# Five square output products: block products in place of plain ones, with the sums of weights formed elsewhere

## The chip, the core and the metric

The kernel runs on one core of a Trainium2 chip, in float32, and computes the whole forward pass of a small model in one program. The metric is the device time of one execution in microseconds. The granted clock of TensorE, as the records show it, has a mean of 0.997 of full speed over the span.

## What is computed

256 tokens of width 1024 go through a first block (a gated feed-forward network; a mixer of three kinds of attention with three gated branches and an output product `w_out`; a second feed-forward network), each with an RMS norm ahead of it and a residual add behind it, and then through two layers of a second block:

```python
for l in range(DEPTH_2):
    h = x @ w_in[l]
    ...
    mix = jnp.concatenate([o_a, o_b], axis=-1) @ w_out[l]
    x = layer_norm(DEEPNORM_ALPHA * x + mix, ln1_g[l], ln1_b[l])
    xa = memory_cross_attn(x, memn, xa_wq[l], xa_wkv[l], xa_wo[l])   # ends with o @ xa_wo[l]
    x = layer_norm(DEEPNORM_ALPHA * x + xa, ln2_g[l], ln2_b[l])
    f = conv_ffn(x, ffn_w_up[l], ffn_conv_w[l], ffn_conv_b[l], ffn_w_down[l])
    x = layer_norm(DEEPNORM_ALPHA * x + f, ln3_g[l], ln3_b[l])
```

The five square output products are `w_out` of the first block and `w_out[l]` and `xa_wo[l]` of the two layers: each takes 256 x 1024 activations times 1024 x 1024 weights and is added to the residual, and a norm follows.

## The kernel before, in words

**Tiles.** The 256 tokens are two tiles of 128 rows. Activations for a product lie turned in XT: 8 chunks of 128 features on the partitions, 256 tokens each. TensorE turns a tile in two batches of four transposes (L997), ScalarE copies them from PSUM (L1444). Weights come in panels of 2 MB; SP loads them into a ring of four slots, each load behind `panel_done` of the panel four before.

**Block products.** Most of the large products, but not the five, are computed in a 2 x 2 split by Strassen's scheme in Winograd's form: seven block products in place of eight, numbered 1 to 7 in the code. Each needs sums of blocks: of weights (`weight_sums`, L1928 to L1946: three VectorE operations of 128 x 1024 per panel at L1939, L1941 and L1943, and a fourth, at L1946 on VectorE for some forms, those in the list `FOURTH_ON_VECTOR`, or else on GpSimd in `fourth_sums`, L631), of activations (`act_sums`, L1949 to L1960, four operations, on XT after both tiles are turned), and of results (adds from PSUM). Semaphores `forms_ready`, `fourth_ready` and `acts_ready` hand them to TensorE.

**The five products.** `residual_product` (L753 to L776, matmuls at L759) is plain: it turns tile 0, multiplies tile 0 into two PSUM banks, 8 chunks x 2 halves, signals `half_done`, turns tile 1, and multiplies it half by half. A float32 matmul is issued as two instructions in the trace, so tile 0 gives 32 matmul records and tile 1 as many. VectorE's `residual` (L1863 to L1878, adds at L1875 and L1877, 512 elements each) adds each half to the residual X and the norm of a tile follows at once: `rms_rows` (L1800, squares at L1807, scale at L1813) in the first block, `layer_norm` (L1816; statistics at L1824 and L1826, scale at L1833 and L1835) in the layers.

**Around them in time.** P_OUT1: ahead of it stand the branch products (TensorE L985) with VectorE's gated adds (L2324, L2348, L2361); behind it FFN2's expansion (TensorE L786), whose sums of weights (forms UP2 and UP2 + 1) VectorE forms while the product runs. L_OUT, in each layer: ahead of it the attention units of `attend(UNITS_2)`; behind it the memory's values (`memory_values(1)`, TensorE L1390), the query product L_WQ (`expand_turned`, L898) and the cross attention (`attend(UNITS_X)`). L_WO: ahead of it the cross attention; behind it the expansion of the conv feed-forward network (`expand_turned`, L898). VectorE's order around L_OUT, by line 2475ff:

```python
attend(UNITS_2, U1, l)
both_tiles()
weight_sums(f0, KD, 512)               # the stage after: L_WQ
layer_norm(15, gains_in(4, l), l, residual(L_OUT + 1, 2, (0, 1, 2, 3), 1.0, ALPHA, l))
dve.wait_ge(turned_out, at(E_X1 + 4, B_LAYER, l))
mid, last = act_sums(XT, XS[0:3], 0)
weight_sums(f0 + 1, KD, 512)
for j in range(LQS):
    combine_fourths = up_combined(j, c0, XQT[:, 4 * j:4 * j + 4, :])
```

**Attention units.** `attend(UNITS_2)` runs 26 units, two for the compressed keys and then, for each tile, eight of the sliding window and the selected blocks and four of the latent kind. A unit goes from engine to engine: scores on TensorE (L1064), logits and their maxima on VectorE (L2089, L2092), exponentials on ScalarE (L1523), transposes on TensorE (L1081), values on TensorE (L1099), output on VectorE (L2128 to L2148). The units are pipelined: each engine's list is written out in order, and `attend` takes a dictionary `between` of further work after a unit. It is the order of each engine's own instruction list, with semaphores between the lists, that sets what runs when; nothing is planned at run time.

Of the kernel before, what the change touches and what calls it, by code (L numbers as in the profile page):

```python
# [25 lines left out]
P = 128  # L26
# [98 lines left out]
def turn_before(b):  # L125
# [9 lines left out]
F_UP2 = F_GATE + GATES  # L135
F_DN2 = F_UP2 + UPS
F_LWIN = F_DN2 + DOWNS
F_LQ = F_LWIN + LWINS
F_LUP = F_LQ + LQS
F_DN = F_LUP + UPS  # L140
F_LAYER = LWINS + LQS + UPS + DOWNS
C_UP1, C_WIN, C_SIDE, C_UP2, C_LWIN = 0, UPS, UPS + WINS, UPS + WINS + GATES, 2 * UPS + WINS + GATES
C_LQ, C_LUP, C_LAYER = C_LWIN + LWINS, C_LWIN + LWINS + LQS, LWINS + LQS + UPS
A_UP1, A_WIN, A_UP2, A_LWIN, A_LQ, A_LUP, A_LAYER = 0, 2, 4, 6, 8, 10, 6
FOURTH_ON_VECTOR = [F_UP1, F_UP1 + 1, F_UP2, F_UP2 + 1] + [F_LQ + F_LAYER * l + j for l in range(LAYERS) for j in range(LQS + UPS)]
APART = (F_WIN, F_LWIN, F_LWIN + F_LAYER)
FORM_PANELS = list(range(P_UP1, P_WIN + WINS)) + [P_WIN + 10 + q for q in range(GATES)] + list(range(P_UP2, P_UP2 + UPS + DOWNS)) + \
    [n + N_LAYER * l for l in range(LAYERS) for n in [L_WIN + j for j in range(LWINS)] + [L_WQ + j for j in range(LQS)] + [L_UP + j for j in range(UPS)] + [L_DN + d for d in range(DOWNS)]]

PER_RSTD, PER_Y, PER_SIG, PER_NORM = 7, 14, 1, 6  # L150
STREAM, LAST = (1, 2, 6, 5, 7, 3, 4), (1, 6, 7, 5, 4, 3, 2)

# [80 lines left out]
def two_blocks_kernel(nc, a, out):  # L233
    ctx = ExitStack()
    with ctx:
# [132 lines left out]
        half_done = sem("half_done")  # L368
# [76 lines left out]

        def quarters(n, chunks, pitch):

            v = ring[:, n % RING, 0:chunks * pitch].rearrange("p (i q c) -> p i q c", q=2, c=pitch)
            h = pitch // 2
            return v[:, :, 0, 0:h], v[:, :, 0, h:pitch], v[:, :, 1, 0:h], v[:, :, 1, h:pitch]  # L450

        def sums_of_weights(f, chunks, pitch):

            if F_GATE <= f < F_GATE + GATES:
# [5 lines left out]
                return [v[:, 0], v[:, 1], quarters(FORM_PANELS[f], chunks, pitch)[2]]  # L460
            if f in APART:
# [21 lines left out]
        def totals(l):  # L483

            order = (5, 6, 7, 3, 0, 1, 2) if l is None else (5, 6, 7, 3, 4, 0, 1)
            return {p: bank(b) for p, b in zip(STREAM, order)}

# [123 lines left out]
        def _(pool):  # L611
# [5 lines left out]
            def fourth_sums(fs):  # L617

                for f in fs:
# [7 lines left out]
                    pool.wait_ge(forms_ready, f + 1)  # L627
                    if F_GATE <= f < F_GATE + GATES:
                        pool.wait_ge(part_done, 2 * (C_SIDE + f - F_GATE) + 1)
                    t2, _, t4 = sums_of_weights(f, chunks, pitch)  # L630
                    nc.gpsimd.tensor_tensor(t4, quarters(n, chunks, pitch)[2], t2, ALU.subtract).then_inc(fourth_ready, 1)  # L631
# [73 lines left out]
            for l in range(LAYERS):  # L705
                fourth_sums(range(F_LWIN + F_LAYER * l, F_LQ + F_LAYER * l))
# [6 lines left out]
                for k, (g, b) in enumerate((("ln1_g_2", "ln1_b_2"), ("ln2_g_2", "ln2_b_2"), ("ln3_g_2", "ln3_b_2"))):  # L713
# [12 lines left out]
        def _(pe):  # L726
# [26 lines left out]
            def residual_product(n0, acts, banks, turn_tile, l=None):  # L753

                n0 = at(n0, N_LAYER, l)

                def product(c, i, h):
                    o = (c % 4) * D + h * 512
                    return mm(bank(banks[2 * i + h]), acts[:, c, i * P:(i + 1) * P],  # L759
                              ring[:, (n0 + c // 4) % RING, o:o + 512], start=(c == 0), stop=(c == KD - 1))  # L760

                turn_tile(0)
                for c in range(KD):
                    if c % 4 == 0:
                        arrived(n0 + c // 4)
                    for h in range(2):
                        last = product(c, 0, h)
                last.then_inc(half_done, 1)
                turn_tile(1)
                for c in range(KD):  # L770
                    last = product(c, 1, 0)
                last.then_inc(half_done, 1)
                for c in range(KD):
                    last = product(c, 1, 1)
                    if c % 4 == 3:
                        last.then_inc(panel_done, 1)  # L776

            def expand(n0, f0, g0, c0, h0, a0, turn_first_tile, turn_second_tile, h_batch, flip):
# [25 lines left out]
                def tail(j):  # L804
# [12 lines left out]
                    pe.wait_ge(fourth_ready, f0 + j + 1)  # L817
# [1758 lines left out]
```

## Time and profile before

| what | value |
|---|---|
| three runs | 1807.29, 1794.82, 1807.1 us, median 1807.1 |
| the profiled execution | 1795.17 us |
| its span, first to last instruction | 1793.4 us |
| TensorE busy | 1727.9 us, 96% of the span |
| VectorE busy | 1127.3 us, 63% |
| ScalarE, GpSimd busy | 358.8 and 202.9 us, 20% and 11% |
| mean granted clock | 0.997 |

Times of instructions below are microseconds from the span's start in the profiled execution. A row of the timeline has the start, the time it took, engine, line, operation, output and input with their shapes, how many instructions are run together in it, and in brackets the engine's idle time ahead of it with what ended that. PE is TensorE's matmuls, DVE VectorE, ACT ScalarE, POOL GpSimd. In a group of the timeline, lines of other engines and tiles between those shown are left out.

### The profile page before, as it was taken

The page shows a single profiled execution, that of the slowest core. Times are in us where ns is not written, and L with a number is a line of the kernel's source. Part 1 is how long each engine was busy: PE and PEld are TensorE (multiplying, and loading weights), DVE is VectorE, ACT ScalarE, POOL GpSimd, SP SyncE. Part 2 cuts the span into 40 slices and gives each one's busy share as a digit, 9 for nine tenths or more (in the row PEclk, how much of TensorE's full clock was granted, in tenths as well). Part 3 has the DMA queues.
Part 4 walks back from the last instruction along what each step waited for, and adds up shares of the span by engine and source line. Part 5 has one row for each costly group of instructions (what it writes and reads, how often), then busy time and mean ns, then how long its engine had stood idle before and what let it go on. Part 6 is the DMA issues. An engine that isn't in the chain of part 4 may idle for free.

```text
span 1793.4 us, 22877 instructions
## 1 busy us (share of the span) xinstructions
PE 1727.9 (96%) x8822; PEld 1309.5 (73%) x8822; DVE 1127.3 (63%) x2159; ACT 358.8 (20%) x884; POOL 202.9 (11%) x131
## 2 busy tenths in 40 slices
PE   7999999999999999999999999999999999999997
PEld 5887478877748885477784869984668767599953
DVE  6776467966655876642272549996712653479985
ACT  1111000034411110202261112220121530222210
POOL 1221211120101212120001000002110000000020
PEclk9999999999999999999999999999999999999999
DMA  9644454514256544536305335544356105165440
GB/s 317 217 149 143 163 188 159 188 48 156 89 165 212 187 155 150 181 102 210 139 6 166 104 118 188 175 155 164 131 139 220 54 2 210 47 212 188 148 159 23
DMA packets 162505, 265.63 MB, mean 148 GB/s; under 512 B 4008, under 2 KB 105684, under 8 KB 162270
## 3 DMA queue, kind: packets, MB, share of 16 engines
q1 hardware_dynamic: 157470, 248.18, 41.1%
q0 software_dynamic: 4768, 15.48, 2.6%
q8 instruction: 70, 1.15, 0.3%
q10 hardware_dynamic: 160, 0.52, 0.1%
q14 instruction: 37, 0.30, 0.1%
HBM read 262.56 MB, written 1.08 MB: 147 GB/s over the span
## 4 chain that ended last, share of the span: by engine, by line
PE 76%; DVE 15%; DVEq 4%; ACT 2%; issue 2%; DMA 1%; SPq 1%; ACTq 0%
PE psum L786 15%; PE psum L946 12%; PE psum L842 10%; PE psum L759 8%; PE psum L898 5%; PE psum L1064 3%; PE psum L1147 3%; PE psum L1347 3%; PE psum L1390 3%; PE psum L1099 3%; DVE work L2509 3%; PE psum L997 2%; DVE ring L1941 2%; PE psum L749 2%; PE psum L884 2%
## 5 line engine op out<-in xcount | busy, mean ns | idle before, releaser
L631 POOL TENSOR_TENSOR work<-ring,work 128x1024 f32<-128x1024 f32 (+1 forms) x57 | 141.4, 2481 | 806.5 <-DVE work L1943 806.5
L946 PE MATMUL psum<-ring,work 128*128 128x512 f32 x352 | 161.1, 593 | 3.5 <-DVE work L2473 3.5
L1939 DVE TENSOR_TENSOR work<-ring 128x1024 f32<-128x1024 f32 (+1 forms) x90 | 110.8, 1232 | 80.3 <-PE psum L946 77.6
L759 PE MATMUL psum<-ring,x_t 128*128 128x512 f32 x320 | 140.0, 595 | 7.4 <-ACT x_t L1444 7.4
L946 PEld LDWEIGHTS psum<-ring,work 128*128 128x128 f32 x352 | 66.3, 190 | 85.1 <-issue 79.9
L946 PE MATMUL psum<-work 128*128 128x512 f32 x264 | 122.5, 592 | 0.0
L759 PEld LDWEIGHTS psum<-ring,x_t 128*128 128x128 f32 x320 | 60.0, 190 | 81.5 <-issue 71.8
L1941 DVE TENSOR_TENSOR ring<-ring 128x1024 f32<-128x1024 f32 (+1 forms) x92 | 113.3, 1232 | 6.8
L1943 DVE TENSOR_TENSOR work<-ring 128x1024 f32<-128x1024 f32 (+1 forms) x90 | 108.2, 1202 | 6.7
L898 PE MATMUL psum<-x_t,ring 128*128 128x128 f32 x832 | 98.0, 276 | 6.9 <-ACT x_t L1444 6.9
L898 PE MATMUL psum<-x_t,work 128*128 128x128 f32 x832 | 101.4, 275 | 0.0
L898 PE MATMUL psum<-work,ring 128*128 128x128 f32 x832 | 101.4, 275 | 0.0
L898 PEld LDWEIGHTS psum<-x_t,ring 128*128 128x128 f32 x832 | 94.9, 192 | 8.8 <-ACT x_t L1444 8.8
L898 PEld LDWEIGHTS psum<-x_t,work 128*128 128x128 f32 x832 | 97.1, 192 | 0.0
L898 PEld LDWEIGHTS psum<-work,ring 128*128 128x128 f32 x832 | 97.1, 192 | 0.0
L946 PEld LDWEIGHTS psum<-work 128*128 128x128 f32 x264 | 49.7, 190 | 62.0 <-issue 60.3
L1064 PE MATMUL psum<-work 128*128 128x256 f32 (+2 forms) x416 | 84.5, 335 | 2.0 <-DVE work L2473 1.7
L2509 DVE SCALAR_TENSOR_TENSOR work<-work 128x254 f32<-128x254 f32 (+1 forms) x176 | 83.5, 526 | 4.0 <-issue 0.9
L786 PE MATMUL psum<-ring,x_t 128*128 128x256 f32 x352 | 82.2, 388 | 3.4 <-ACT x_t L1444 2.2
L786 PE MATMUL psum<-work,x_t 128*128 128x256 f32 x352 | 83.2, 379 | 0.0
L786 PE MATMUL psum<-ring,work 128*128 128x256 f32 x352 | 83.1, 379 | 0.0
L1444 ACT ACTIVATE work<-psum 128x512 f32<-128x512 f32 (+4 forms) x84 | 45.0, 561 | 176.0 <-PE psum L997 144.5
(265 smaller groups left out, 2833.8 us busy)
## 6 DMA issues: line engine op xcount, KB each, us to landing
ring<-in_ffn_w_up_dram SPq DMA_DIRECT2D x66, 1024.0 KB, 7.8
ring<-in_w_in_dram SPq DMA_DIRECT2D x21, 2048.0 KB, 7.9
ring<-in_ffn_w_down_dram SPq DMA_DIRECT2D x20, 2048.0 KB, 7.9
ring<-in_ffn_w_gate_dram SPq DMA_DIRECT2D x22, 1024.0 KB, 5.4
ring<-in_xa_wkv_dram SPq DMA_DIRECT2D x8, 2048.0 KB, 7.9
ring<-in_w_out_dram SPq DMA_DIRECT2D x6, 2048.0 KB, 8.8
ring<-in_xa_wq_dram SPq DMA_DIRECT2D x4, 2048.0 KB, 7.8
ring<-in_xa_wo_dram SPq DMA_DIRECT2D x4, 2048.0 KB, 9.9
```

Of the source, the lines that this page charges most:

```text
L631: nc.gpsimd.tensor_tensor(t4, quarters(n, chunks, pitch)[2], t2, ALU.subtract).then_inc(fourth_ready, 1)
L759: return mm(bank(banks[2 * i + h]), acts[:, c, i * P:(i + 1) * P], ring[:, (n0 + c // 4) % RING, o:o + 512], start=(c == 0), stop=(c == KD ...
L786: last = mm(corners(j)[p], acts[p][:, i, :], rhs[:, i, :], start=(i == 0), stop=(i == KD // 2 - 1))
L842: last = mm(row_corners(j)[p], acts[p][:, i, :], rhs[:, i, :], start=(i == 0), stop=(i == KD // 2 - 1))
L898: last = mm(corners(j)[p][:, c * P:(c + 1) * P], weights[:, i, c * P:(c + 1) * P], acts[p][:, i, :], start=(i == 0), stop=(i == KD // 2 - 1))
L946: last = mm(sums[p], acts[p][:, q, :], rhs[:, i, :], start=(q == 0), stop=(q == KF // 2 - 1))
L1064: last = mm(PS[:, o:o + x["keys"]], q, k[:, 0:x["keys"]], start=(c == 0), stop=(c == len(pairs) - 1))
L1099: last = mm(PO[:, c:c + dv], pt, values(x, s, kb), start=first, stop=final)
L1939: v.tensor_tensor(t3, b22, b12, ALU.subtract)
L1941: v.tensor_tensor(b12, b12, b11, ALU.subtract)
L1943: v.tensor_tensor(t2, b22, b12, ALU.subtract).then_inc(forms_ready, 1)
L2509: last = v.scalar_tensor_tensor(dst, UP[:, q, 0:T - t], CWT[:, 2 - t, k:k + 1], dst, ALU.mult, ALU.add)
```

## The change

The five products are computed as seven block products too. TensorE's new `shared_product` turns tile 0, then runs product 1 for the first panel, product 2 for the first panel, product 1 for the second; turns tile 1; then the rest: product 2 for the second panel and 6, 5, 3, 7, 4, each two panels of two matmuls. It waits for sums of weights and of activations ahead of 6, for the last activations' sum ahead of 3, and for GpSimd's fourth sums and VectorE's add of product 2 ahead of 4, as 4 is written to the bank that product 2 used. VectorE's new `shared_in` adds 1, 2, 6, 5 and 3 to the residual for the first tile, whose norm follows, and then 7 and 4 for the second. Ahead of `memory_values(1)` TensorE waits for the add of product 7.

VectorE forms the new sums of weights, three operations of 128 x 1024 for each of two panels, at these places: P_OUT1's in the branch adds; L_OUT's as six single steps after units 9, 11, 13, 15, 17 and 19 of `attend(UNITS_2)`; L_WO's in L_WQ between the results of its first panel. GpSimd forms two fourth sums for each product, behind product 2. The sums of activations of the product (`act_sums_of`) stand in VectorE's list ahead of the next stage's sums of weights, and wait for the second turn.

```diff
                     pool.wait_ge(forms_ready, f + 1)
+                    if f in OF_OUTS:
+                        chunks, pitch = 4, D
+                        pool.wait_ge(share_done, 6 * (OF_OUTS.index(f) // 2) + 2)
...
+            fourth_sums([F_OUT1, F_OUT1 + 1])
             pool.wait_ge(rows_ready, 10)
...
+                    if k < 2:
+                        f0 = (F_LOUT, F_LWO)[k] + F_LAYER * l
+                        fourth_sums([f0, f0 + 1])
...
-            def residual_product(n0, acts, banks, turn_tile, l=None):
+            def shared_product(n0, f0, a0, turn_tile, l=None):
...
+                def product(p, d):
+                    rhs = moving(f0 + d, n0 + d, 4, D)[p]
+                    for i in range(2):
+                        q = 2 * d + i
+                        last = mm(share_bank(p), acts[p][:, q, :], rhs[:, i, :], start=(q == 0), stop=(q == KD // 2 - 1))
+                    return last
                 turn_tile(0)
+                arrived(n0)
+                product(1, 0)
+                product(2, 0)
+                arrived(n0 + 1)
+                product(1, 1).then_inc(share_done, 1)
                 turn_tile(1)
+                product(2, 1).then_inc(share_done, 1)
+                pe.wait_ge(forms_ready, f0 + 2)
+                pe.wait_ge(acts_ready, a0 + 1)
+                product(6, 0)
+                product(6, 1).then_inc(share_done, 1)
+                product(5, 0)
+                product(5, 1).then_inc(share_done, 1)
+                pe.wait_ge(acts_ready, a0 + 2)
+                product(3, 0)
+                product(3, 1).then_inc(share_done, 1)
+                product(7, 0)
+                product(7, 1).then_inc(share_done, 1)
+                pe.wait_ge(share_fourth, 2 * k + 2)
+                pe.wait_ge(share_in, 2 * k + 1)
+                product(4, 0).then_inc(panel_done, 1)
+                product(4, 1).then_inc(panel_done, 1)
...
+                pe.wait_ge(share_in, 4 * l + 4)
                 memory_values(1, (0, 1), (6, 7))
...
-            def residual(n, number, banks, scale_new, scale_old, l=None):
+            def shared_in(n, k, scale_old, l=None):
...
                 def tile_in(i):
-                    half(i, 0)
-                    half(i, 1)
+                    if i == 0:
+                        add(1, quads)
+                        dr()
+                        add(2, quads[:, 0:1, :]).then_inc(share_in, 1)
+                        add(6, quads[:, 1:4, :])
+                        dr()
+                        add(5, quads[:, 1::2, :])
+                        dr()
+                        add(3, quads[:, 1:2, :])
+                    else:
+                        add(7, quads[:, 2:4, :]).then_inc(share_in, 1)
+                        dr()
+                        add(4, quads[:, 2:3, :])
                 return tile_in
+
+            def act_sums_of(b_last):
+
+                dve.wait_ge(turned_out, b_last)
+                mid, last = act_sums(XT, XS[0:3], 0)
+                mid.then_inc(acts_ready, 1)
+                last.then_inc(acts_ready, 1)
...
                 last.then_inc(rows_ready, 1)
+            weight_sums(F_OUT1, 4, D)
...
                     v.tensor_tensor(y(i, h), y(i, h), part(i, h), ALU.add)
+            weight_sums(F_OUT1 + 1, 4, D)
...
+            act_sums_of(B_Y + 4)
             weight_sums(F_UP2, KD, 512)
             weight_sums(F_UP2 + 1, KD, 512)
-            rms_rows(8, 2, both_halves(residual(P_OUT1 + 1, 1, (0, 1, 2, 3), 1.0, 1.0)))
+            rms_rows(8, 2, shared_in(P_OUT1, 0, 1.0))
...
-                attend(UNITS_2, U1, l)
+                out_steps = [step for d in range(2) for step in weight_sum_steps(F_LOUT + F_LAYER * l + d, 4, D)]
+                attend(UNITS_2, U1, l, {9 + 2 * x: step for x, step in enumerate(out_steps)})
                 both_tiles()
+                act_sums_of(at(E_O + 4, B_LAYER, l))
                 f0, c0 = F_LQ + F_LAYER * l, C_LQ + C_LAYER * l
                 weight_sums(f0, KD, 512)
-                layer_norm(15, gains_in(4, l), l, residual(L_OUT + 1, 2, (0, 1, 2, 3), 1.0, ALPHA, l))
+                layer_norm(15, gains_in(4, l), l, first_half(shared_in(L_OUT, 1 + 2 * l, ALPHA, l)))
...
                     combine_fourths = up_combined(j, c0, XQT[:, 4 * j:4 * j + 4, :])
+                    if j == 0:
+                        weight_sums(F_LWO + F_LAYER * l, 4, D)
+                        weight_sums(F_LWO + F_LAYER * l + 1, 4, D)
...
                 attend(UNITS_X, U1 + len(UNITS_2), l)
                 both_tiles()
+                act_sums_of(at(E_OX + 4, B_LAYER, l))
                 f0, c0 = F_LUP + F_LAYER * l, C_LUP + C_LAYER * l
                 weight_sums(f0, KD, 512)
-                layer_norm(17, gains_in(5, l), l, residual(L_WO + 1, 3, (0, 1, 2, 3), 1.0, ALPHA, l))
+                layer_norm(17, gains_in(5, l), l, first_half(shared_in(L_WO, 2 + 2 * l, ALPHA, l)))
```

`weight_sum_steps` is the old `weight_sums` cut into its three operations. For the forms of the five products, and for the forms two behind them, it no longer waits for the panel that used the same buffer before, as these forms have places of their own.

## Rows read from the trace of the kernel before

**Rows 1.** The page: busy time of the engines, and the chain's shares by engine.

```profile
PE 1727.9 (96%) x8822; PEld 1309.5 (73%) x8822; DVE 1127.3 (63%) x2159; ACT 358.8 (20%) x884; POOL 202.9 (11%) x131
...
PE 76%; DVE 15%; DVEq 4%; ACT 2%; issue 2%; DMA 1%; SPq 1%; ACTq 0%
```

**Rows 2.** Timeline of TensorE in the first layer's L_OUT.

```profile
935.70 14.00 PE L759 MATMUL psum<-ring,x_t 128*128 128x512 f32 x32 [0.74 <-ACT x_t L1444]
...
951.31 14.00 PE L759 MATMUL psum<-ring,x_t 128*128 128x512 f32 x32 [0.74 <-ACT x_t L1444]
965.15 13.90 PE L1390 MATMUL psum<-ring,work 128*128 128x512 f32 x32
```

**Rows 3.** Groups by line and shape: busy us, mean ns | idle before, releaser.

```profile
L2324 DVE TENSOR_TENSOR work<-psum,work 128x512 f32<-128x512 f32 x12 | 7.6, 686 | 14.4 <-PE psum L985 14.4
...
L1906 DVE SCALAR_TENSOR_TENSOR x_res<-psum,x_res 128x1024 f32<-128x1024 f32 x6 | 7.3, 1225 | 0.5
...
L1955 DVE TENSOR_TENSOR work<-x_t 128x512 f32<-128x512 f32 x9 | 6.2, 691 | 41.5 <-ACT x_t L1444 41.5
...
L1902 DVE SCALAR_TENSOR_TENSOR x_res<-x_res,psum 128x2048 f32<-128x2048 f32 x2 | 4.6, 2286 | 0.3 <-PE psum L946 0.3
```

**Rows 4.** Timeline of VectorE in the first layer's L_OUT.

```profile
935.07 1.23 DVE L1939 TENSOR_TENSOR work<-ring 128x1024 f32<-128x1024 f32 x1
...
938.98 1.23 DVE L1946 TENSOR_TENSOR work<-ring,work 128x1024 f32<-128x1024 f32 x1
...
951.85 0.69 DVE L1824 BATCH_NORM_STATS2 work<-x_res 128x6 f32<-128x512 f32 x1
...
956.16 0.75 DVE L1835 SCALAR_TENSOR_TENSOR x_res<-x_res,stat,work 128x512 f32<-128x512 f32 x1
```

**Rows 5.** Timeline of GpSimd and VectorE in the second feed-forward network.

```profile
585.82 2.73 POOL L631 TENSOR_TENSOR work<-ring,work 128x1024 f32<-128x1024 f32 x1 [9.79 <-DVE work L1943]
...
586.26 2.44 DVE L1955 TENSOR_TENSOR work<-work 128x128 f32<-128x128 f32 x1
...
588.78 0.29 DVE L1957 TENSOR_TENSOR work<-work 128x128 f32<-128x128 f32 x1
```

**Rows 6.** Timeline of TensorE and VectorE around P_OUT1.

```profile
510.62 14.00 PE L759 MATMUL psum<-ring,x_t 128*128 128x512 f32 x32 [0.74 <-ACT x_t L1444]
...
526.06 1.22 DVE L1807 CUSTOM_DVE_ANT_0 work<-x_res 128x1024 f32<-128x1024 f32 x1
...
528.06 1.42 DVE L1813 SCALAR_TENSOR_TENSOR work<-x_res,stat,work 128x512 f32<-128x512 f32 x2 [0.54 <-ACT stat L1429]
...
547.18 3.72 PE L786 MATMUL psum<-ring,x_t 128*128 128x256 f32 x16 [0.74 <-ACT x_t L1444]
```

**Rows 7.** Timeline of the first layer's L_WO and the head of the expansion.

```profile
1026.65 14.00 PE L759 MATMUL psum<-ring,x_t 128*128 128x512 f32 x32 [0.74 <-ACT x_t L1444]
...
1061.36 0.75 DVE L1835 SCALAR_TENSOR_TENSOR x_res<-x_res,stat,work 128x512 f32<-128x512 f32 x1
...
1063.51 3.84 PE L898 MATMUL psum<-x_t,ring 128*128 128x128 f32 x32 [0.69 <-ACT x_t L1444]
```

**Rows 8.** Busy time by stretch, in L_WQ: length, PE, PEld, DVE, ACT, POOL, clock.

```profile
996.60:1009.00 12.40, 11.76 (x106) 11.56 (x104) 3.51 (x6) 0.00 (x0) 0.00 (x0) 1.00 0.54 170
```

**Rows 9.** Timeline of the first layer's attention units: ScalarE, TensorE, VectorE.

```profile
910.67 0.49 ACT L1523 ACTIVATE work<-work,stat 128x256 f32<-128x256 f32 x1
...
911.57 0.60 PE L1081 MATMUL psum<-ident_flip,work 128*128 128x128 f32 x4
...
913.77 0.49 ACT L1523 ACTIVATE work<-work,stat 128x256 f32<-128x256 f32 x1
...
915.24 0.17 DVE L2128 RECIPROCAL stat<-stat 128x2 f32<-128x2 f32 x1 [0.23 <-PE psum L1099]
...
915.96 0.60 PE L1081 MATMUL psum<-ident_flip,work 128*128 128x128 f32 x4
```

**Rows 10.** Timeline of TensorE at the start of the program.

```profile
10.05 1.94 PE L997 MATMUL psum<-ident_flip,work 128*128 128x128 f32 x8 [10.05 <-DVE work L1813]
12.68 5.96 PE L786 MATMUL psum<-ring,x_t 128*128 128x256 f32 x16 [0.69 <-ACT x_t L1444]
```

More of the change, by code:

```diff
@@ L486, in totals, with share_bank @@
             return {p: bank(b) for p, b in zip(STREAM, order)}
+        def share_bank(p):
+            return bank({1: 0, 2: 1, 6: 2, 5: 3, 3: 6, 7: 7, 4: 1}[p])
         block = ctx.enter_context(nc.Block())
@@ L705, in _ @@
             for l in range(LAYERS):
-                fourth_sums(range(F_LWIN + F_LAYER * l, F_LQ + F_LAYER * l))
+                fourth_sums(range(F_LWIN + F_LAYER * l, F_LOUT + F_LAYER * l))
                 pool.wait_ge(panel_done, L_WIN + N_LAYER * l + LWINS)
@@ L751, in rows_stationary @@
                 last.then_inc(panel_done, 1)
-            def residual_product(n0, acts, banks, turn_tile, l=None):
+            def shared_product(n0, f0, a0, turn_tile, l=None):
                 n0 = at(n0, N_LAYER, l)
[L757 to L760, printed above, removed]
-                turn_tile(0)
[L763 to L768, printed above, removed]
-                turn_tile(1)
[L770 to L776, printed above, removed]
+                k = OUT_FORMS.index(f0)
+                acts = stationary(XT, XS[0:3], 0)
+                def product(p, d):
[4 more added lines that the diff above has]
+                    return last
+                turn_tile(0)
+                arrived(n0)
[3 more added lines that the diff above has]
+                product(1, 1).then_inc(share_done, 1)
+                turn_tile(1)
+                product(2, 1).then_inc(share_done, 1)
[14 more added lines that the diff above has]
+                product(4, 1).then_inc(panel_done, 1)
@@ L1880, in both_halves, with add @@
-            def both_halves(half):
-                def tile_in(i):
-                    half(i, 0)
-                    half(i, 1)
-                return tile_in
+            def shared_in(n, k, scale_old, l=None):
+                quads = X[:, :, :].rearrange("p i (h c) -> p (i h) c", h=2)
+                def add(p, x):
+                    if p == 4:
+                        dve.wait_ge(panel_done, at(n + 2, N_LAYER, l))
+                    else:
+                        dve.wait_ge(share_done, 6 * k + SHARES.index(p) + 1)
+                    m = x.shape[1]
+                    t = share_bank(p)[:, None, :].to_broadcast([P, m, 512]) if m > 1 else share_bank(p)[:, None, :]
+                    if scale_old != 1.0 and p == 1:
+                        return v.scalar_tensor_tensor(x, x, scale_old, t, ALU.mult, ALU.add)
+                    return v.tensor_tensor(x, t, x, ALU.add)
+                def tile_in(i):
+                    if i == 0:
[7 more added lines that the diff above has]
+                        add(3, quads[:, 1:2, :])
+                    else:
+                        add(7, quads[:, 2:4, :]).then_inc(share_in, 1)
+                        dr()
+                        add(4, quads[:, 2:3, :])
+                return tile_in
@@ L1925, in first_half, with weight_sum_steps, third, first @@
                 return lambda i, h: tile_in(i) if h == 0 else None
[L1927 removed]
+            def weight_sum_steps(f, chunks, pitch):
                 n = FORM_PANELS[f]
[L1931 to L1936 removed]
                 b11, b12, b21, b22 = quarters(n, chunks, pitch)
                 t2, t3, t4 = sums_of_weights(f, chunks, pitch)
[L1939 to L1946 removed]
+                def third():
+                    if f >= 2 and f not in APART and f not in OF_OUTS and f - 2 not in OF_OUTS:
+                        dve.wait_ge(panel_done, FORM_PANELS[f - 2] + 1)
+                    slot_of, value = loaded(n)
+                    if n == 0:
+                        dve.wait_ge(first_gate_in, 16)
+                    dve.wait_ge(w_loaded[slot_of], value)
+                    v.tensor_tensor(t3, b22, b12, ALU.subtract)
+                    dr()
+                def first():
+                    v.tensor_tensor(b12, b12, b11, ALU.subtract)
+                    dr()
+                def second():
+                    v.tensor_tensor(t2, b22, b12, ALU.subtract).then_inc(forms_ready, 1)
+                    if f in FOURTH_ON_VECTOR:
+                        dr()
+                        v.tensor_tensor(t4, b21, t2, ALU.subtract).then_inc(fourth_ready, 1)
+                return [third, first, second]
+            def weight_sums(f, chunks, pitch):
+                for step in weight_sum_steps(f, chunks, pitch):
+                    step()
             def act_sums(acts, sums, first_tile):
```

97 lines of the change are left out of this document (43 added, 54 removed).

## The prediction, made blind

> **What bounds the kernel now.** First the page: TensorE is busy for 1727.9 us of the span of 1793.4, 96%, and has 76% of the chain that ended last; VectorE has 15% of that chain [rows 1]. So a matmul taken away is worth its time, unless TensorE then waits for what VectorE must do for it. The question of this change is therefore answered in six places: the five products, and the attention units in which the new sums of weights stand. For these I read the groups by line and shape for durations, then the timeline of each place.
>
> **What is saved.** A product now is two stretches of 32 matmul instructions; the second goes from 951.31 to the next matmul at 965.15 [rows 2], 13.84 for 32, so 0.43 each. The seven block products are 7 x 4 x 2 = 56 instructions instead of 64: 8 x 0.43 = 3.44 us less for each product, **17.2 for five**, if TensorE never waits.
>
> **What one product then looks like.** Let S be its first matmul. Before the second turn stand 12 instructions (5.16 us); the turn takes 1.85 (935.70 to 951.31 less 32 x 0.43); so product 2 ends at S+8.75, and 6, 5, 3, 7 and 4 at S+12.2, 15.6, 19.05, 22.5 and 25.9, against S+29.45 before (935.70 to 965.15 in the second kind of product [rows 2]).
>
> VectorE's line in the same time is new. It can form the sums of activations only after the turn, four of 0.69 [rows 3], from S+7.03 to S+9.87. Before, nothing of the kind stood there: VectorE began the next stage's sums of weights ahead of S, at 935.07 with S at 935.70, and was through 5.14 later (938.98 + 1.23 [rows 4], four operations). Now these four stand *behind* the sums of activations, and the adds of the product behind them. The two fourth sums of GpSimd are released by the end of product 2, at S+8.9, right into this. The slots of the panels come free at product 4's two halves, S+24.2 and S+25.9, not later than before, so SP's loads are no later except by what the product itself is; behind GpSimd's two sums stand only loads of gains for norms further on.
>
> Here one row decides much. While a fourth sum of GpSimd ran (585.82, 2.73 us) a VectorE sum that takes 0.29 alone took 2.44 [rows 5]. I take a hold of 2.15 us for each fourth sum that meets a VectorE operation with both inputs in SBUF, and two of them meet the sums of weights: **4.3 us per product**. Bounds: 0 (they miss each other, or an add from PSUM is what they meet) and 2 x 2.73 = 5.5. I take 4.3, as the sums of weights leave no gap to slip through.
> The Trainium skill ("SBUF — State Buffer", section "SBUF: two separate sides") says that a VectorE operation with two SBUF inputs and a GpSimd operation take the port pair that they share as an exclusive lock, for the whole instruction. The trace agrees as far as this row goes (2.44 for 0.29); held for the whole 2.73 each, a product would pay 5.5, and the sum below would be some 6 higher.
>
> **L_OUT, twice.** Sums of activations to S+9.87, sums of weights 5.14 and holds 4.3: S+19.3. Then the adds, each priced by its size [rows 3]: product 1 into 2048 elements 2.29 (S+21.6), product 2 0.69 (22.35), product 6 into 1536, between 0.69 and 2.29, taken as 1.70 (24.05), product 5 into 1024, 1.23 (25.35), product 3 0.69 (26.1). The norm of the first tile takes 5.06 from the second statistics to its rows (951.85 to 956.91 [rows 4]), and the first statistics 0.7 ahead of them: S+32.0. Only then comes the add of product 7 (1.23): S+33.2, and that is what TensorE now waits for ahead of the memory values. They began at S+29.45 and will begin at S+33.35: **+3.9 each, 7.8 for two layers**. TensorE is idle for 33.35 - 25.9 = 7.45 us there. Without the holds it is -0.4 each; with 5.5, +5.1.
>
> **L_WO, twice.** The same chain, with nothing for TensorE to do beside it. Adds of 7 and 4 end at S+33.9, the second norm 5.9 later at S+39.8; from the second tile's rows to the head of its expansion passed 1.40 (1062.11 to 1063.51 [rows 7]): S+41.2, against 1063.51 - 1026.65 = S+36.86. **+4.35 each, 8.7 for two.** Bounds: 0.05 and 5.5 each, by the holds.
>
> **P_OUT1, once.** S is 510.62 [rows 6]. Two panels' sums of weights, 10.3, instead of one stand between: sums of activations and holds to 524.8, weights to 535.1, add 1 to 537.4, add 2 to 538.15. Product 4 waits for this (same bank), from 533.1 on. Adds 6, 5 and 3 to 542.0; the RMS norm takes 3.42 (526.06 to 529.48): first rows at 545.4. Adds 7 and 4, second norm: rows at 550.85, head of the second tile 552.25 against 547.18. **+5.1**, bounds 0.8 and 6.3.
>
> **The sums of weights of the products.** Six operations for each product. Those of P_OUT1 stand between branch adds where VectorE idles for 14.4 us in all [rows 3], 7.7 wanted: nothing; at most 0.4, as the hole that they hit is 3.45 where 3.83 is wanted. Those of L_WO stand in a stretch of 12.40 us with VectorE busy 3.51 [rows 8]: nothing. If that cover were gone they would cost 7.7 each.
> Those of L_OUT stand as six single steps in the attention units 9 to 19. Idle rows end the matter where there are some; in the units up to about 17 VectorE has no idle row, the first wait for TensorE there is at 915.24, of 0.23 [rows 9]. There each step, 1.23 and a drain (1.30), pushes the logits, then ScalarE's exponentials, then the transposes. The slack left: exponentials end at 911.16 and the transposes start at 911.57 in the one unit, 914.26 and 915.96 three units on [rows 9]. So three steps cost 3.75, the fourth brings 5.05 less the 0.3 of slack, the fifth falls into slack of 1.7, the sixth leaves 0.5: **5.3 each, 10.6 for two layers**. Bounds 0 (all slack: VectorE later waits for TensorE anyway) and 7.7 (none).
>
> **The clock.** After TensorE's idle 10.05 us at the start the first 16 matmuls of the expansion took 5.96 [rows 10], the same 16 later 3.72 [rows 6]: 2.24 more, though the granted clock reads 1.00 there. No other wait of TensorE before is near that length. The new idle of 7.45 in L_OUT is the nearest to it: I take 2.24 for each, **4.5**; the other three new idle places (5.1 and 4.6 long) I take at 0, upper end 6.7.
>
> **Sum.** 5.1 + 7.8 + 8.7 + 10.6 + 4.5 = **+36.7 us** (the 3.44 saved per product is in each of these ends already). The profiled execution took 1795.17 with a span of 1793.4, so it would become 1831.9. The three timed runs lie in two groups, 1794.82 and 1807.1 to 1807.29, 12.4 apart, and the profiled one belongs to the lower. On the median of 1807.1 the forecast is **1843.8**.
>
> **Rivals.**
> *B, no holds*: GpSimd and VectorE pass each other in the products. For: the fourth sums start 0.1 after VectorE is through with its sums of activations, and adds from PSUM might not be held. Against: the row of 2.44. Takes 4.3 x 5 = 21.5 off, and the idle of L_OUT falls to 3.1, so also the 4.5 of the clock: +10.7, 1817.8.
> *C, the attention units absorb their steps*: the later units wait for TensorE, so VectorE catches up. For: the wait at 915.24. Against: no idle before it, and TensorE's own work is what waits. Sum without 10.6: 1833.2.
> *D, TensorE stays the bound (the other side, faster)*: the place is the add of product 7. If it ends by S+25.9, product 4's end, the 3.44 are kept each time: 1807.1 - 17.2 = 1789.9. It decides at sums of weights done by S+11.9 (19.3 less 7.45). For: TensorE has 76% of the chain. Against: sums of activations can't end ahead of S+9.87 and 5.14 follow, S+15.0 even with no hold, so another 3.1 would have to come out of the norm.
> *E, every new idle of TensorE slows its clock*, not that of L_OUT alone: three more times 2.24, 1850.5. For: 5.96 against 3.72. Against: the granted clock, and that 5 us is half of the 10 that the row has.
> The Trainium skill ("TensorE: Matmul & The Clock Gate", section "Why this matters for your kernels") warns to leave no idle stretches between bursts, as the clock then falls back to half, from 2.4 to 1.2 GHz. The first matmuls' 5.96 fits that, the granted clock's 1.00 does not show it; by that rule E is right.
>
> **How the numbers follow.** Forecast 0.55, B 0.14, C 0.15, D 0.05, E 0.11. The 80% range goes from 1810 (B with part of C) to 1857 (E with holds of 5.5); D and all that is below it, and some of E, are left out. About 1% is what a measurement of this kernel tells from no change. The most that can be saved is 17.2, 0.95%, so faster by over 1% needs D and luck between the two groups of runs: 0.03. Within 1% (1789 to 1825): the rest of D, B, and a part of C and of the forecast if the median falls in the lower group: 0.25. Slower: 0.72.
>
> **What would show it.** Right: TensorE idle ahead of the memory values for some 7 us, released by VectorE's add of product 7; VectorE's sums of weights at 2 to 3 us instead of 1.23 beside GpSimd's fourth sums; transposes of the attention units late by some 5 us from the steps on; 16 matmuls above 3.72 after the idle. Wrong: no idle there (D), sums of weights at 1.23 beside running fourth sums (B), attention as long as before (C).

## The result, and the profile after

The changed kernel takes 1838.17 us (median of four runs, 1836.69 to 1839.45) against 1807.19 before: a ratio of 1.0192 over all runs, with an interval of 1.0157 to 1.0226 (the medians alone give 1.0171). It is slower, by 31.0 us in the medians; whether by 2% the interval leaves open. The two profiled executions, 1795.17 and 1836.69, are 41.5 apart.

The page of the changed kernel, busy times and the chain's shares:

```profile
PE 1738.6 (95%) x8782; PEld 1317.6 (72%) x8782; DVE 1222.0 (67%) x2224; ACT 358.1 (20%) x884; POOL 234.0 (13%) x141
...
PE 68%; DVE 20%; DVEq 6%; ACT 2%; issue 2%; DMA 1%; SPq 1%; ACTq 0%
```

40 matmul instructions are gone (8822 to 8782), and yet TensorE is busy 10.7 us longer than in [rows 1]. VectorE is busy 94.7 us longer, and its share of the chain rose from 15% to 20%. So two things are to be looked for: a chain that runs over VectorE, and matmuls that take longer.

TensorE in the first layer's L_OUT (to set beside [rows 2]; L805 is the product, L1444 the memory values, L1051 a turn):

```profile
947.82 5.42 PE L805 MATMUL psum<-ring,x_t 128*128 128x512 f32 x12 [0.74 <-ACT x_t L1499]
...
970.40 3.61 PE L805 MATMUL psum<-ring,x_t 128*128 128x512 f32 x8
980.99 16.40 PE L1444 MATMUL psum<-ring,work 128*128 128x512 f32 x32 [6.98 <-DVE x_res L1931]
997.23 1.04 PE L1051 MATMUL psum<-ident_flip,x_res 128*128 128x128 f32 x8
```

The product itself is through 26.2 after its first matmul, where it was 29.6. Then TensorE waits 6.98 for VectorE's add (L1931), and the 32 matmuls of the memory values, 13.90 before, take 16.40. They begin at 980.99 - 947.82 = 33.17 in place of 29.45; in the second layer at 32.82.

VectorE and GpSimd in the same stretch (L2010 to L2021 the next stage's sums of weights, L1930 and L1931 the adds, L668 the two fourth sums; to set beside [rows 4, 5]):

```profile
956.99 0.68 DVE L2040 TENSOR_TENSOR work<-x_t,work 128x512 f32<-128x512 f32 x1
957.59 3.38 DVE L2010 TENSOR_TENSOR work<-ring 128x1024 f32<-128x1024 f32 x1
961.04 3.22 DVE L2014 TENSOR_TENSOR ring<-ring 128x1024 f32<-128x1024 f32 x1
964.34 1.23 DVE L2018 TENSOR_TENSOR work<-ring 128x1024 f32<-128x1024 f32 x1
...
967.15 2.28 DVE L1930 SCALAR_TENSOR_TENSOR x_res<-x_res,psum 128x2048 f32<-128x2048 f32 x1
...
979.05 0.75 DVE L1890 SCALAR_TENSOR_TENSOR x_res<-x_res,stat,work 128x512 f32<-128x512 f32 x1
979.72 2.00 DVE L1931 TENSOR_TENSOR x_res<-psum,x_res 128x1024 f32<-128x1024 f32 x2
```

```profile
956.99 6.19 POOL L668 TENSOR_TENSOR ring<-ring,work 128x1024 f32<-128x1024 f32 x2 [148.72 <-PE psum L805]
```

The reader is to see three things: the sums of weights start only at 957.59, behind the sums of activations; the two of them that run beside GpSimd's take 3.38 and 3.22 and the next 1.23; and the add that TensorE waits for starts right behind the first tile's norm.

TensorE behind the other two kinds of product, P_OUT1 ([rows 6]) and L_WO ([rows 7]):

```profile
512.66 5.42 PE L805 MATMUL psum<-ring,x_t 128*128 128x512 f32 x12 [0.74 <-ACT x_t L1499]
...
539.88 6.48 PE L805 MATMUL psum<-ring,x_t 128*128 128x512 f32 x8 [4.47 <-DVE x_res L1931]
...
553.84 3.72 PE L840 MATMUL psum<-ring,x_t 128*128 128x256 f32 x16 [0.69 <-ACT x_t L1499]
...
1044.99 5.42 PE L805 MATMUL psum<-ring,x_t 128*128 128x512 f32 x12 [0.74 <-ACT x_t L1499]
...
1075.17 1.11 PE L1051 MATMUL psum<-ident_flip,x_res 128*128 128x128 f32 x4 [4.00 <-DVE x_res L1890]
...
1078.46 5.24 PE L952 MATMUL psum<-x_t,ring 128*128 128x128 f32 x32 [0.69 <-ACT x_t L1499]
...
1085.81 3.84 PE L952 MATMUL psum<-x_t,ring 128*128 128x128 f32 x32 [0.69 <-ACT x_t L1499]
```

The head of a tile is the first matmul of the next stage on that tile. The heads of the second tile, 553.84 and 1085.81 here, come at 41.18 behind the product's first matmul (36.56 before) and at 40.82 (36.86 before), 41.18 in the second layer. Behind each wait the first matmuls run slow: 8 in 6.48 us where 8 took 3.61 above, 32 in 5.24 where 32 take 3.84. The granted clock in three stretches behind such waits (the last three rows) and in two elsewhere (columns: stretch, length, busy time of PE, PEld, DVE, ACT, POOL, then the clock, the DMA's busy share and GB/s):

```profile
1378.50:1381.50 3.00, 3.00 (x9) 2.37 (x9) 0.00 (x0) 0.00 (x0) 0.00 (x0) 0.50 0.59 153
477.00:484.00 7.00, 5.50 (x16) 3.32 (x16) 5.95 (x17) 1.61 (x4) 0.00 (x0) 0.52 0.01 4
540.00:546.00 6.00, 6.00 (x8) 2.37 (x8) 5.12 (x7) 0.41 (x2) 0.00 (x0) 0.54 0.15 38
979.50:985.50 6.00, 4.51 (x6) 1.93 (x7) 4.92 (x10) 0.41 (x2) 0.00 (x0) 0.50 0.84 334
1075.00:1081.00 6.00, 4.77 (x20) 3.97 (x21) 5.26 (x10) 1.36 (x3) 0.00 (x0) 0.50 1.10 352
```

0.50 of 2.4 GHz is the lower level, 1.2 GHz. The first two stretches lie in work that the change doesn't touch; VectorE's first new sum of weights starts at 483.65. The kernel before ran the same work of 477 to 484 at the full clock:

```profile
477.00:484.00 7.00, 5.45 (x24) 3.16 (x24) 5.87 (x17) 1.50 (x4) 0.00 (x0) 1.00 0.01 4
```

Last, the attention units. From the last eight matmuls of the memory values that stand between them to L_OUT's first matmul the kernel before took 935.70 - 886.56 = 49.14, the changed one 947.82 - 892.87 = 54.95 (second layer 49.40 and 54.95). The rows are the one of before, then those of the changed kernel:

```profile
886.56 3.70 PE L1390 MATMUL psum<-ring,work 128*128 128x512 f32 x8
```

```profile
892.87 3.70 PE L1444 MATMUL psum<-ring,work 128*128 128x512 f32 x8
...
908.90 0.71 PE L1118 MATMUL psum<-work 128*128 128x128 f32 x4 [1.10 <-DVE stat L2172]
```

TensorE now waits for VectorE's logits (L2172), 4.5 us in seven waits over the program; before it was one of 0.2.

Against the working of the forecast, for the two profiled executions:

| term | forecast | measured |
|---|---|---|
| P_OUT1, from its first matmul to the second head | +5.1 | 41.18 - 36.56 = +4.6 |
| L_OUT, start of the memory values, two layers | +7.8 | 3.72 + 3.37 = +7.1 |
| L_WO, second head, two layers | +8.7 | 3.96 + 4.32 = +8.3 |
| attention units, two layers | +10.6 | 5.81 + 5.55 = +11.4 |
| clock in the memory values, two layers | +4.5 | 2.50 + 2.70 = +5.2 |
| all else | 0 | +4.9 |
| sum | +36.7 | +41.5 |

"All else" is three slow places of TensorE. The stretch at 477 to 484, ahead of P_OUT1, costs 2.0. In the first layer's feed-forward network TensorE waits 2.05 for VectorE at 1230.71, where it waited 1.39, and the matmuls behind run at a mean granted clock of 0.66: 2.4 together. The stretch at 1378.50 to 1381.50, at 0.50, costs 1.7. Small gains elsewhere take 1.1 off. None of these three has work of the five products in it.

### The profile page after: what moved, and what is told of

Read it like the earlier page. It is cut to its first block, busy times and chain, and to the rows that moved or that the text cites. A ratio compares the mean times of both kernels' runs of the same rounds, so it can differ in the third digit from the quotient of the medians.

```text
span 1834.9 us, 22934 instructions
## 1 busy us (share of the span) xinstructions
PE 1738.6 (95%) x8782; PEld 1317.6 (72%) x8782; DVE 1222.0 (67%) x2224; ACT 358.1 (20%) x884; POOL 234.0 (13%) x141
## 4 chain that ended last, share of the span: by engine, by line
PE 68%; DVE 20%; DVEq 6%; ACT 2%; issue 2%; DMA 1%; SPq 1%; ACTq 0%
PE psum L840 14%; PE psum L1000 11%; PE psum L896 10%; PE psum L952 4%; PE psum L1444 3%; PE psum L1201 3%; PE psum L1118 3%; PE psum L1401 3%; PE psum L1153 3%; DVE ring L2014 3%; DVE work L2592 3%; PE psum L1051 2%; DVE work L2018 2%; DVEq L2011 2%; PE psum L805 2%
## 5 line engine op out<-in xcount | busy, mean ns | idle before, releaser
L668 POOL TENSOR_TENSOR work<-ring,work 128x1024 f32<-128x1024 f32 (+1 forms) x57 | 141.4, 2481 | 806.2 <-DVE work L2018 806.2
L2010 DVE TENSOR_TENSOR work<-ring 128x1024 f32<-128x1024 f32 (+1 forms) x100 | 132.1, 1321 | 84.7 <-PE psum L1000 81.0
L2014 DVE TENSOR_TENSOR ring<-ring 128x1024 f32<-128x1024 f32 (+1 forms) x102 | 135.5, 1328 | 7.3
L2018 DVE TENSOR_TENSOR work<-ring 128x1024 f32<-128x1024 f32 (+1 forms) x100 | 120.4, 1204 | 7.2
L668 POOL TENSOR_TENSOR ring<-ring,work 128x1024 f32<-128x1024 f32 x13 | 38.3, 2960 | 468.3 <-PE psum L805 427.5
L1118 PE MATMUL psum<-work 128*128 128x256 f32 (+2 forms) x416 | 88.9, 347 | 6.3 <-DVE stat L2172 4.5
L1118 PEld LDWEIGHTS psum<-work 128*128 128x128 f32 (+1 forms) x416 | 67.3, 200 | 20.3 <-issue 11.3
L1051 PE MATMUL psum<-ident_flip,work 128*128 128x128 f32 (+2 forms) x456 | 66.8, 281 | 15.1 <-DVE work L1868 10.2
```

What stands on the lines that cost most here:

```text
L1051: last = nc.tensor.transpose(bank(turn_bank(b))[0:width, c:c + rows_in], x, ident[0:rows_in, 0:rows_in])
L1118: last = mm(PS[:, o:o + x["keys"]], q, k[:, 0:x["keys"]], start=(c == 0), stop=(c == len(pairs) - 1))
L2010: v.tensor_tensor(t3, b22, b12, ALU.subtract)
L2014: v.tensor_tensor(b12, b12, b11, ALU.subtract)
L2018: v.tensor_tensor(t2, b22, b12, ALU.subtract).then_inc(forms_ready, 1)
```

## The experiments

Six kernels ran. All but the last two are the changed kernel with one thing altered. The kernel before, run in between on the same chip, took 1801.61 (14 runs) beside the first four and 1805.45 (11 runs) beside the last two. The changed kernel was not run again beside them, and the kernel before moved by up to 5.6 us from one set of runs to another. A difference of a few us from the changed kernel's 1838.17 is therefore no evidence by itself; the times inside the profiles carry the argument.

**Holds: GpSimd's fourth sums later.** GpSimd waits until VectorE has formed the next stage's sums of weights.

```diff
+OUT_NEXT = [F_UP2 + 2] + [f + F_LAYER * l + 1 for l in range(LAYERS) for f in (F_LQ, F_LUP)]
...
                         pool.wait_ge(share_done, 6 * (OF_OUTS.index(f) // 2) + 2)
+                        pool.wait_ge(forms_ready, OUT_NEXT[OF_OUTS.index(f) // 2])
```

> From the changed kernel (1838.2), GpSimd's two fourth sums of each product start only when VectorE has formed the next stage's sums of weights. Theory (VectorE's sums with two SBUF inputs are held while GpSimd's run, adds from PSUM are not): the two sums of weights that took 3.4 and 3.2 us go back to 1.23, the memory values start about 29.0 after the product's first matmul in place of 33.2, TensorE's wait ahead of them falls from 7.0 to about 2.9, the two heads behind L_WO and the one behind P_OUT1 come 4.1 earlier: 5 x 4.1 = 20.5, up to 5 more if the shorter wait keeps the clock up: 1813 to 1818. Rival 1 (the long sums have another cause, such as TensorE reading the same panel): they stay above 3 us, 1838. Rival 2 (the fourth sums hold whatever VectorE does, so also the adds): add 1 goes from 2.28 to above 4, and the time stays within 5 us of 1838.

Measured: 1819.77 (ratio to before 1.0102, 1.0069 to 1.0135), 18.4 below the changed kernel and 2 above the upper end of the expectation. VectorE and GpSimd in L_OUT of the first layer, then of the second (L2023 is the fourth sum of the next stage, on VectorE; L1932 the add of product 1; L670 GpSimd's sums):

```profile
956.98 1.23 DVE L2020 TENSOR_TENSOR work<-ring 128x1024 f32<-128x1024 f32 x1
958.65 3.16 DVE L2023 TENSOR_TENSOR work<-ring,work 128x1024 f32<-128x1024 f32 x1 [0.44 <-issue]
961.73 2.27 DVE L1932 SCALAR_TENSOR_TENSOR x_res<-x_res,psum 128x2048 f32<-128x2048 f32 x1
...
1486.32 1.23 DVE L2023 TENSOR_TENSOR work<-ring,work 128x1024 f32<-128x1024 f32 x1
1487.47 2.28 DVE L1932 SCALAR_TENSOR_TENSOR x_res<-x_res,psum 128x2048 f32<-128x2048 f32 x1
```

```profile
958.38 5.64 POOL L670 TENSOR_TENSOR ring<-ring,work 128x1024 f32<-128x1024 f32 x2 [155.00 <-DVE work L2020]
...
1486.41 5.69 POOL L670 TENSOR_TENSOR ring<-ring,work 128x1024 f32<-128x1024 f32 x2 [153.17 <-DVE work L2020]
```

This settles both rivals. The sums that no longer run beside GpSimd's take 1.23, so the hold is theirs and not the ring's or TensorE's. In the first layer GpSimd started 0.27 ahead of L2023 and that one took 3.16; in the second it started 0.09 behind it, and L2023 took 1.23. The add from PSUM takes 2.27 while GpSimd runs: it is not held. The memory values begin at 30.95 in the layer with the one hold and at 28.67 in the one without, against 33.17 and 32.82; the heads behind L_WO come at 36.67 and 37.40. TensorE still waits 4.78 and 2.49 ahead of the memory values, and these still lose 1.8 each to the clock (15.54 for 13.73 from their start to the next matmul): that is what the expectation had left open.

In one place the expectation missed. Behind P_OUT1 the head comes at 38.61, 2.6 earlier than in the changed kernel and not 4.1. Product 4 now waits 1.80 for GpSimd's late sums, and the 16 matmuls of the first tile, the second row, run slowly and hold up the second tile's turn:

```profile
534.88 3.70 PE L807 MATMUL psum<-ring,x_t 128*128 128x512 f32 x8 [1.80 <-POOL ring L670]
...
541.92 5.41 PE L842 MATMUL psum<-ring,x_t 128*128 128x256 f32 x16 [0.69 <-ACT x_t L1501]
```

**Order: the next stage's sums first.**

```diff
-            act_sums_of(B_Y + 4)
             weight_sums(F_UP2, KD, 512)
-            weight_sums(F_UP2 + 1, KD, 512)
+            act_sums_of(B_Y + 4)
...
-            network(G_UP2, F_UP2, C_UP2, UPS, B_N3 + 4, h_batch_2)
+            network(G_UP2, F_UP2, C_UP2, UPS, B_N3 + 4, h_batch_2, lambda: weight_sums(F_UP2 + 1, KD, 512))
...
-                act_sums_of(at(E_O + 4, B_LAYER, l))
                 f0, c0 = F_LQ + F_LAYER * l, C_LQ + C_LAYER * l
                 weight_sums(f0, KD, 512)
+                act_sums_of(at(E_O + 4, B_LAYER, l))
...
-                act_sums_of(at(E_OX + 4, B_LAYER, l))
                 f0, c0 = F_LUP + F_LAYER * l, C_LUP + C_LAYER * l
                 weight_sums(f0, KD, 512)
+                act_sums_of(at(E_OX + 4, B_LAYER, l))
```

> From the changed kernel, the next stage's sums of weights go back ahead of the sums of activations (as in the kernel before), and the second panel's of P_OUT1's next stage behind the next sums of activations. Theory (the chain of VectorE behind the second turn is what TensorE waits for; 5.1 of it are these sums and 4.1 the holds that they meet): memory values at 26.9 after the first matmul of the product in place of 33.2, head behind L_WO at 34.8 in place of 40.8, head behind P_OUT1 at about 33 in place of 41.2: 2 x 6.3 + 2 x 6.0 + 8 = 33, and about 5 of the clock: 1800 to 1806, below the kernel before. Rival (TensorE is bound by its own matmuls, the 3.44 saved per product being lost to the clock alone): no more than 10 us, 1828 or above.

Measured: 1807.15 (1.0031 of before, 1.0004 to 1.0058), 31.0 below the changed kernel: 1 above the expectation, and not below the kernel before. VectorE's and TensorE's rows in the first layer's L_OUT:

```profile
947.86 1.22 DVE L2021 TENSOR_TENSOR work<-ring,work 128x1024 f32<-128x1024 f32 x1
951.60 0.69 DVE L2035 TENSOR_TENSOR work<-x_t 128x512 f32<-128x512 f32 x1 [2.51 <-ACT x_t L1499]
...
963.94 0.69 DVE L1931 TENSOR_TENSOR x_res<-psum,x_res 128x512 f32<-128x512 f32 x1 [2.21 <-PE psum L805]
```

```profile
944.59 5.42 PE L805 MATMUL psum<-ring,x_t 128*128 128x512 f32 x12 [0.74 <-ACT x_t L1499]
...
971.70 14.00 PE L1444 MATMUL psum<-ring,work 128*128 128x512 f32 x32 [0.93 <-DVE x_res L1931]
```

The sums of weights are done while the second tile is turned, VectorE waits for TensorE's products again (2.21), and the memory values begin at 27.11 and 27.12 and run at the full clock, granted 1.00. The heads come at 33.12 behind P_OUT1, which is the 3.44 of the saved matmuls ahead of the 36.56 before, and at 35.12 and 35.48 behind L_WO. What the changed kernel loses in the products is therefore the order of VectorE's list and the holds that this order meets.

**Steps: L_OUT's sums out of the busy units.**

```diff
-                attend(UNITS_2, U1, l, {9 + 2 * x: step for x, step in enumerate(out_steps)})
+                attend(UNITS_2, U1, l, {1: lambda: [step() for step in out_steps[0:3]]})
                 both_tiles()
+                for step in out_steps[3:6]:
+                    step()
```

> From the changed kernel, the six single steps of sums of weights leave the attention units 9 to 19: three stand ahead of the second unit, where VectorE idles 4.5 us, three behind the last unit, where it idles 7.6. Theory (each step in a unit without slack pushes TensorE): the first matmul of L_OUT comes 5.5 earlier in each layer, 11.0 in all: 1827. Rival C (the units absorb the steps and the 5.5 are the fallen clock): the 5.5 stay or shrink to the clock's part, 1834 to 1838.

Measured: 1827.14, 11.0 below the changed kernel. The units take 941.46 - 892.32 = 49.14 again (second layer 49.34):

```profile
892.32 3.70 PE L1444 MATMUL psum<-ring,work 128*128 128x512 f32 x8
...
941.46 5.42 PE L805 MATMUL psum<-ring,x_t 128*128 128x512 f32 x12 [0.74 <-ACT x_t L1499]
```

Rival C falls: the units do not absorb the steps, and the clock, which did fall in them in the changed kernel, has no part that shows. In the second run, which keeps the steps in the units, the granted clock was 1.00 throughout the first layer's units and fell to 0.53 in part of the second's: they took 54.65 and 54.96. So the steps cost 5.5 without any fall of the clock.

**Clock: the wait filled.** Matmuls that nothing reads, on a free bank, in TensorE's wait.

```diff
+                for c in range(8):
+                    mm(bank(5), MEMT[:, 0, 0:P], MEMT[:, 0:2, :], start=(c == 0), stop=(c == 7))
                 pe.wait_ge(share_in, 4 * l + 4)
                 memory_values(1, (0, 1), (6, 7))
```

> From the changed kernel, 16 matmul instructions whose result nothing reads (6.9 us at full clock, on a bank that is free) stand in TensorE's wait ahead of the memory values, in both layers; nothing else is changed. Theory (the idle stretch brings the clock down): the 32 matmuls of the memory values take 13.9 in place of 16.4 and the time falls by 2 x 2.5 to 1833, with their start unchanged. Rival (the clock falls there for a reason that does not hang on TensorE's idle time): 16.4 stays, 1838, or more where the fill itself runs slowly.

Measured: 1832.65, 5.5 below the changed kernel.

```profile
973.91 7.03 PE L1466 MATMUL psum<-work 128*128 128x512 f32 x16
981.06 14.00 PE L1444 MATMUL psum<-ring,work 128*128 128x512 f32 x32
```

The memory values start where they did (33.17 and 32.88) and take 14.00 and 13.93 in place of 16.40 and 16.59: TensorE's idle time is what brought the clock down there, and 2.5 a layer is its price.

**Both repairs.** Order and steps together; in L_OUT the next stage's sums stand behind both norms, as the time ahead of the second turn is now taken by three of the steps.

```diff
                 act_sums_of(at(E_O + 4, B_LAYER, l))
                 f0, c0 = F_LQ + F_LAYER * l, C_LQ + C_LAYER * l
-                weight_sums(f0, KD, 512)
                 layer_norm(15, gains_in(4, l), l, first_half(shared_in(L_OUT, 1 + 2 * l, ALPHA, l)))
+                weight_sums(f0, KD, 512)
```

> The two repairs together: in P_OUT1 and L_WO the next stage's sums of weights ahead of the sums of activations, in L_OUT behind both norms; the six steps of L_OUT's own sums out of the attention units, three ahead of the second unit, three behind the last. Theory (the time lost is VectorE's chain behind the second turn and the steps, both apart from each other): the second run's 1807 less the third run's 11, so 1796, some 5 below the kernel before (1801.6), with heads at 33.1 and 35.1 and the memory values at 27.1 after the first matmul of their products, and L_OUT's first matmul as soon after the attention units as before the change. Rival 1 (what the steps cost and what the order costs hide behind each other): 1803 to 1807. Rival 2 (the gain is lost to the clock, which falls somewhere else): landmarks as the theory says, and the time above 1801.

Measured: 1792.72 against 1805.45, 0.9939 of before (0.9915 to 0.9963), 12.7 faster: more than expected. The landmarks are those of the expectation: heads at 33.12, 35.11 and 35.47, memory values at 27.11, units 49.12 and 49.35. The sums of weights by their group, here and then in the changed kernel:

```profile
L2014 DVE TENSOR_TENSOR ring<-ring 128x1024 f32<-128x1024 f32 x98 | 122.8, 1253 | 7.3
L2010 DVE TENSOR_TENSOR work<-ring 128x1024 f32<-128x1024 f32 x96 | 118.6, 1235 | 52.1 <-PE psum L1000 46.9 <-DMA ring<-in_w_out_dram 4.0 <-DMA ring<-in_ffn_w_up_dram 1.0
```

```profile
L2014 DVE TENSOR_TENSOR ring<-ring 128x1024 f32<-128x1024 f32 x98 | 132.7, 1354 | 7.0
L2010 DVE TENSOR_TENSOR work<-ring 128x1024 f32<-128x1024 f32 x96 | 129.3, 1347 | 50.6 <-PE psum L1000 46.9 <-DMA ring<-in_w_out_dram 2.5 <-DMA ring<-in_ffn_w_up_dram 1.1
```

9.9 and 10.7 us are gone from the two lines: 20.6 for five products, 4.12 each.

**The add of product 7 earlier.** As the fifth, with that add (`seventh`, taken out of `shared_in`) in the first tile's norm in L_OUT.

```diff
+                def seventh():
+                    add(7, quads[:, 2:4, :]).then_inc(share_in, 1)
+                return tile_in, seventh
...
-                layer_norm(15, gains_in(4, l), l, first_half(shared_in(L_OUT, 1 + 2 * l, ALPHA, l)))
+                tile_in, seventh = shared_in(L_OUT, 1 + 2 * l, ALPHA, l)
+                layer_norm(15, gains_in(4, l), l, first_half(tile_in), seventh)
```

> As the fifth run, and in L_OUT the add of product 7 stands in the first tile's norm, where VectorE waits for ScalarE's root, and no longer behind it. Theory (TensorE's last 0.9 us of waiting ahead of the memory values hangs on that add): memory values at 26.1 in place of 27.1 after the product's first matmul, and 2 us less in all: 1794, which against the fifth run is about what can be told. Rival (product 4's end or the sums of activations bound it): 27.1 and no change.

Measured: 1792.17. The wait is gone and the memory values begin at 965.72 - 939.70 = 26.02:

```profile
939.70 5.42 PE L805 MATMUL psum<-ring,x_t 128*128 128x512 f32 x12 [0.74 <-ACT x_t L1499]
...
965.72 13.90 PE L1444 MATMUL psum<-ring,work 128*128 128x512 f32 x32
```

The place is right; the 2 us can't be told in the medians, 0.55 apart.

## Why the prediction came out as it did

*What is saved.* 3.44 a product was right: with the order repaired the head behind P_OUT1 comes that much earlier than before the change, and with the sixth run's add L_OUT's memory values do too (26.02 for 29.45). Behind L_WO only 1.75 and 1.40 of it are left in the fifth run; why was not tested.

*The chain behind the second turn.* Right in place, order and size, within 0.7 us for each kind of product (the table above).

*The holds.* Forecast 2.15 for each fourth sum, 4.3 a product; measured 3.38 + 3.22 - 2 x 1.23 = 4.14 in L_OUT and 4.12 over all. That adds from PSUM are not held was taken without a row in the forecast's sum; the run with the later fourth sums shows it. The kernel before had such a row already, an add from PSUM that takes its usual 0.69 beside a running sum of GpSimd:

```profile
264.24 2.35 POOL L631 TENSOR_TENSOR work<-ring,work 128x1024 f32<-128x1024 f32 x1 [6.28 <-DVE work L1943]
```

```profile
264.99 0.69 DVE L1980 TENSOR_TENSOR work<-work,psum 128x512 f32<-128x512 f32 x1 [0.83 <-PE psum L842]
```

The Trainium skill ("SBUF — State Buffer", section "SBUF: two separate sides") has the port pair taken for the whole instruction. The rows agree: the held sum started 0.6 behind GpSimd's start and ended 3.98 behind it, 2.75 plus its own 1.23, and GpSimd's sum in [rows 5] took 2.73. The forecast had worked out from that rule a price of the whole instruction for each hold, 5.5 a product; measured, a hold costs only what is left of GpSimd's instruction, and VectorE's held sum gets done between the two of GpSimd.

*The attention units.* Forecast 5.3 a layer from a count of the slack unit by unit; measured 5.81 and 5.55, and 0 with the steps taken out.

*The hidden sums.* Those of P_OUT1 and L_WO cost next to nothing, as forecast. In the fourth run, with the same sums ahead of P_OUT1, its first matmul came at 510.82, against 510.62 before; from the turn behind the memory values to L_WO's first matmul it is 47.76 against 47.77.

*The clock: here a step failed.* The forecast charged 2.24 for each L_OUT and nothing for "the other three new idle places", which it took to be too short. In L_OUT the fall is there and the term was mis-sized only a little (2.50 and 2.70); that is in part luck, as the row that it was taken from showed a granted clock of 1.00. But the clock fell in those three places as well, behind waits of 4.0 and 4.5, as rival E said. Their heads are late by less than was forecast without it all the same: they hang on the second tile's norm on VectorE, which TensorE's slow matmuls did not move. VectorE has no wait for TensorE between the add of product 1 and the second norm there. So the zero was right for a reason that the forecast did not have. And the clock fell where nothing was changed, at 477 to 484, near 1230 and near 1378, which no term held: these places make up the 4.9 that are missing in the sum. Why it fell there stays open.

*From the sum to the median.* The forecast put its +36.7 on a median of 1807.1 and came to 1843.8; the medians are 31.0 apart, the profiled executions 41.5. So the 5.7 between forecast and median is what two misses leave of each other: the sum was 4.9 short for the profiled executions, and the median on which it was put was 12 above the execution that it was worked out from. That they partly cancel is luck. The forecast saw two groups of runs before and had no cause for them; the last section has one.

*Rivals.* B fell by the 3.38 and 3.22, C by the third run. D did not come: its condition, sums of weights done early, could not be met by the order as it stood, as was argued. The fifth and sixth runs come near it by another order, with 12.7 and 13.3 of the 17.2. E came true as an event and, in the changed kernel, not as a price.

## What to carry to other kernels

A product with fewer matmuls hands work to the engine that prepares and gathers it; count that engine's list from the moment at which its inputs exist, and put what doesn't need these inputs ahead of it. Work that is spread in single steps over a pipeline without slack was paid for the most part here (5.5 us a layer for six steps of 1.23), and cost nothing ahead of the busy units and behind them, where the engine idles. Before GpSimd is given a sum beside VectorE, look at which of VectorE's operations read two inputs from SBUF in that time: those waited here (up to 3.38 for 1.23), adds from PSUM did not (2.27).

## What the runs showed that was not expected

The kernel before has no two groups of runs but a clock that varies. Over 14 runs its mean granted clock goes from 0.998 to 0.987 and its time with it: 1794.33 at 0.998, 1801.21 at 0.992, 1808.25 at 0.987. The same stretch of work, with TensorE busy for 5.45 and 5.50 of 7.00 us, ran at 1.00 in the profiled execution of the one kernel and at 0.52 in that of the other. The changed kernel ran at 0.978 to 0.981 in all four runs, within 2.8 us. Time and clock move together over some 14 us, so part of what separates two medians of this kernel can be the clock, and landmarks counted from a product's own first matmul tell more than the total.

Behind a wait of 2.49 (second layer of the run with the later fourth sums) the memory values took 15.54 to the next matmul, in place of 13.73; behind one of 0.93 they took 13.84. The Trainium skill ("TensorE: Matmul & The Clock Gate", section "Why this matters for your kernels") warns of idle stretches between bursts of matmuls. The filled wait agrees: 14.00 with the fill, 16.40 without.
